# NSA attention stage: two heads scored together on the two 64-row halves of the PE array, the mask added in the vector engine's drain of PSUM, all three branches summed in one PSUM tile

**Profile.** One profiled execution on the slowest core, in us unless ns is written; L12 is line 12 of the kernel. 1 busy time (PEld: TensorE's weight loads), 2 busy tenths in 40 slices (PEclk: granted clock), 3 DMA queues, 4 the chain that ended last, 5 costly groups with the idle time before them and its releaser, 6 DMA issues. The chain is left out here.

```text
span 719.1 us, 16397 instructions; the slowest of 8 cores (707.9 to 719.1 us)
## 1 busy us (share of the span) xinstructions
PE 610.5 (85%) x7072; PEld 491.7 (68%) x7072; DVE 416.5 (58%) x647; ACT 299.8 (42%) x449; POOL 136.9 (19%) x108
## 2 busy tenths in 40 slices
PE   3999999997988797999857888868888568899997
PEld 3788788886975483677624777767777446678885
DVE  4751529545167623565377555445542559799995
ACT  5612110112237634434235454424532345687872
POOL 0122121225000201011054654434500000000000
PEclk9999999999999998999967999879997959999999
DMA  8430101114739570000003000110201049889990
GB/s 234 157 87 30 60 29 59 57 32 123 205 74 276 136 204 0 1 1 1 1 1 120 29 28 9 62 32 4 91 5 61 3 130 312 290 267 333 334 308 29
DMA packets 22534, 75.82 MB, mean 105 GB/s; under 512 B 2624, under 2 KB 3520, under 8 KB 22080
## 3 DMA queue, kind: packets, MB, share of 16 engines
q1 hardware_dynamic: 22320, 74.75, 33.8%
q10 hardware_dynamic: 144, 0.04, 0.0%
HBM read 73.21 MB, written 0.52 MB: 103 GB/s over the span
## 5 line engine op out<-in xcount | busy, mean ns | idle before, releaser
L331 PE MATMUL psum<-u,split 128*128 128x512 f32 (+1 forms) x248 | 93.5, 377 | 14.4 <-DVE u L386 11.1
L562 DVE TENSOR_TENSOR last_split<-kept,last_split 128x1024 fp32r<-128x1024 f32 x80 | 93.3, 1218 | 4.0 <-ACT last_split L557 4.0
L332 PE MATMUL psum<-u,split 128*128 128x512 f32 (+1 forms) x248 | 92.6, 373 | 0.0
L333 PE MATMUL psum<-u,split 128*128 128x512 f32 (+1 forms) x248 | 92.3, 372 | 0.0
L557 ACT ACTIVATE last_split<-kept 128x1024 fp32r<-128x1024 f32 x80 | 78.4, 1052 | 0.0
L277 ACT ACTIVATE split<-raw 128x1024 fp32r<-128x1024 f32 x16 | 17.0, 1061 | 119.3 <-PE psum L333 112.4
L262 POOL TENSOR_TENSOR split<-raw,split 128x1024 fp32r<-128x1024 f32 x16 | 40.4, 2525 | 133.6 <-ACT split L277 133.6
L331 PEld LDWEIGHTS psum<-u,split 128*128 128x128 f32 x248 | 47.4, 191 | 24.3 <-DVE u L386 11.1
L570 PE MATMUL psum<-last_split,own_split 128*128 128x512 f32 x144 | 57.7, 401 | 5.1 <-DVE own_split L2138 2.2
L572 PE MATMUL psum<-last_split,own_split 128*128 128x512 f32 x144 | 56.3, 391 | 0.0
L571 PE MATMUL psum<-last_split,own_split 128*128 128x512 f32 x144 | 56.1, 390 | 0.0
(11 more groups left out here) (306 smaller groups left out, 1309.1 us busy)
## 6 DMA issues: line engine op xcount, KB each, us to landing
kept<-w_last SPq DMA_DIRECT2D x80, 512.0 KB, 7.8
raw<-w_first SPq DMA_DIRECT2D x16, 512.0 KB, 3.8
raw<-w_own SPq DMA_DIRECT2D x12, 512.0 KB, 7.4
tiles_rk<-x SPq DMA_DIRECT2D x8, 512.0 KB, 11.3
attn_tiles<-w_own SPq DMA_DIRECT2D x6, 512.0 KB, 7.6
kept<-w SPq DMA_DIRECT2D x2, 1024.0 KB, 9.8
attn_tiles<-w_tok SPq DMA_DIRECT2D x1, 1120.0 KB, 9.9
tiles_rk<-w_own SPq DMA_DIRECT2D x2, 512.0 KB, 5.6
```

Of the source, the lines that this page charges most:

```text
L331: pe.matmul(out, W[:, s, 0, c, :], hi_of(U)[:, c, cols], start=c == 0, stop=False)
L332: pe.matmul(out, W[:, s, 0, c, :], lo_of(U)[:, c, cols], start=False, stop=False)
L333: last = pe.matmul(out, W[:, s, 1, c, :], hi_of(U)[:, c, cols], start=False, stop=c == KC - 1)
L562: dve.tensor_tensor(self.W[s][:, 1], self.raw[self.raw_slot(u)[0]], self.W[s][:, 0].bitcast(F32), ALU.subtract).then_inc(self.split[s], 1)
```

**Timings so far.**

| what | value |
|---|---|
| time of the kernel, median of 3 runs | 719.0 us |
| profiled execution, span of the slowest core (core 1) | 719.1 us |
| spans of the 8 cores | 707.9 to 719.1 us |
| `compress`, core 1 | 243 to 278 us |
| `attention`, core 1: first maximum to the last copy of its output | 278.2 to 357.0 us |
| 340.5 to 350.5 us: busy PE, DVE, ACT | 9.48, 4.12, 3.66 us |
| 345 to 358 us: busy PE, DVE, ACT | 9.65, 4.68, 2.41 us |
| DVE maximum of 128x640 and of 128x63 from PSUM (L993, L995) | 822 and 213 ns |
| DVE pass with a scalar over 128x512 floats in SBUF (L1502) | 0.42 us |
| DVE copy of four turned tiles, 128x512 (L1013) | 683 ns |
| ACT exponential of 128x640 and of 128x63 (L1038, L1040) | 792 and 306 ns |
| ACT copy of four turned tiles, 128x512 (L1044) | 598 ns |
| PE transposes (L962), 128x128 | 14 in 1.84 us |
| DVE reciprocal of 96x512, once in the stage (L1009) | 3339 ns |

**Task.**

```python
def masked_softmax(s, mask):
    s = jnp.where(mask, s.astype(jnp.float32), NEG_INF)
    return jax.nn.softmax(s, axis=-1) * mask
...
qh = rms_norm(q, q_gain)
k_cmp = rms_norm(compress_blocks(heads(kc), ...), k_gain[0])
k_slc = rms_norm(heads(ks), k_gain[1])
k_win = rms_norm(heads(kw), k_gain[2])
...
p_c = masked_softmax((qblk @ k_cmp.T) * scale, cmask);  o_c = p_c @ v_cmp
p_s = masked_softmax((qblk @ kg.T) * scale, smask);     o_s = p_s @ vg
p_w = masked_softmax((qblk @ kwin.T) * scale, wmask);   o_w = p_w @ vwin
...
out = o_c * sigmoid(g_c) + o_s * sigmoid(g_s) + o_w * sigmoid(g_w)   # per head
```

**Modification.** Scores: the keys are used as they lie in `NSA`, group 0 in rows 0 to 63 and group 1 in rows 64 to 127, with no padded copy. The gains of queries and keys are multiplied into three copies of the queries, one for each branch. The two heads of a pair are scored by matmuls of 64 rows each, issued alternately, into four PSUM banks. The mask matmuls are gone: one VectorE pass (`tensor_tensor_reduce`) reads the scores from PSUM, adds the mask, writes the negated sum to SBUF and leaves the row extreme. ScalarE takes the exponential from SBUF to SBUF, in place. VectorE then multiplies the probabilities by gate over row sum, in place, before they are turned. The values are the stationary operand now, 64 columns for each group, and the turned probabilities are streamed by them in 128 columns; all blocks of all branches add into one tile of PSUM, already the right way round. The three combining passes and the flip of the output are gone. Four pair steps take the place of eight units. Of seven groups of turned tiles for each pair, ScalarE copies six and VectorE one (before: four for each unit, two each). The window scores of the first pair move from the end of `compress` into `attention`.

The diff, cut; in `attention` the lines that are taken out are left out (they stand in the kernel above):

```diff
@@ -116,7 +115,9 @@
     k = np.arange(T)[None, :]
     whole = np.where((k <= q) & (k >= pad), 0.0, NEG)
     near = np.where((k <= q) & (q - k < 512) & (k >= pad), 0.0, NEG)[:, WIN_AT:]
-    return np.concatenate([whole, near], 1).astype(np.float32)
+    n = np.arange(CMP_W)[None, :]
+    blocks = np.where((16 * n + 31 <= q) & (16 * n >= pad) & (n < NCMP), 0.0, NEG)
+    return np.concatenate([whole, near, blocks], 1).astype(np.float32)
 
 
 @contextmanager
...
 
 
+CMP, SLC, WIN = range(3)
+
+
+def queries_of(NSA, kind):
+
+    at = T - (1 + kind) * OWN
+    return NSA[:, 0:PAIRS, at:at + OWN]
+
+
...
-            dve.tensor_scalar(GAIN, par(A, QG), HD ** -0.5, None, ALU.mult).then_inc(gain, 1)
+            dve.tensor_scalar(GAINS, par(A, KG, 3), par(A, QG), HD ** -0.5, ALU.mult, ALU.mult).then_inc(gain, 1)
             for u in range(1, N_UNITS):
                 stream.rest(dve, u)
                 if u == 6:
@@ -652,18 +662,19 @@
                                       ALU.mult).then_inc(normed, 1)
             dve.wait_ge(gain, 1)
             dve.wait_ge(turned, 1)
-            dve.tensor_scalar(NSA[:, 0:PAIRS, OWN_COLS], PS[:, 2, :].rearrange("p (j n) -> p j n", n=P), GAIN, None,
-                              ALU.mult)
-
-
-def compress(nc, A, WK, PS, NSA, KPAD, KPC, VC, masks_in, MASKS, IDENTB, w1_in, POS, W2, SUM_BY, GATES, RJ, SPREAD, spread_by, LORA, lora_in, R):
+            for kind in (CMP, SLC, WIN):
+                dve.tensor_scalar(queries_of(NSA, kind), PS[:, 2, :].rearrange("p (j n) -> p j n", n=P),
+                                  GAINS[:, kind:kind + 1], None, ALU.mult)
...
         @block.gpsimd
         def _(pool):
-            for b in range(2):
-                pool.memset(KPAD[64:128, 2 * b, :], 0.0).then_inc(zeros, 1)
-                pool.memset(KPAD[0:64, 2 * b + 1, :], 0.0).then_inc(zeros, 1)
-            pool.wait_ge(zeros, 4)
-            pool.tensor_copy(IDENTB, cst(A, "ident")).then_inc(ident_in, 1)
+            pool.memset(VC, 0.0).then_inc(empty, 1)
 
...
-            dve.memset(KPC, 0.0).then_inc(step, 1)
             dve.wait_ge(k_root, 1)
             dve.reciprocal(KR, KR).then_inc(step, 1)
-            dve.wait_ge(step, 3)
-            for g in range(2):
-                rows = slice(64 * g, 64 * g + 64)
-                dve.scalar_tensor_tensor(KPC[rows, g, :], PS[rows, 5, 0:NCMP], par(A, KG)[rows], KR[rows, :],
-                                         ALU.mult, ALU.mult)
+            dve.wait_ge(step, 2)
+            dve.tensor_tensor(KEYC, PS[:, 5, 0:NCMP], KR, ALU.mult)
 
@@ -770,16 +774,12 @@
                 pe.wait_ge(moved[v], 32)
                 kv = KV[:, v].rearrange("p g (n s) -> p (g n) s", s=16)
                 for p in range(16):
-                    last = pe.matmul(PS[0:BLOCKS, 2, v * CMP_HID:(v + 1) * CMP_HID], kv[:, 0:BLOCKS, p], W1[:, v, p, :],
+                    last = pe.matmul(PS[0:BLOCKS, 7, v * CMP_HID:(v + 1) * CMP_HID], kv[:, 0:BLOCKS, p], W1[:, v, p, :],
                                      start=p == 0, stop=p == 15)
                 last.then_inc(hidden, 1)
 
-            pe.wait_ge(ident_in, 1)
-            pe.wait_ge(masked, 1)
-            pe.wait_ge(zeros, 4)
-            pe.wait_ge(keys_in, 4)
             pe.wait_ge(clamped, 1)
-            scores_of_all(pe, PS, NSA, KPAD, IDENTB, MASKS, 0)
+            scores_of_all(pe, PS, NSA, 0)
             pe.wait_ge(gelu, 1)
             for v in range(2):
                 last = pe.transpose(PS[:, 4, v * 2 * PER:v * 2 * PER + BLOCKS], H[0:BLOCKS, v, :], cst(A, "ident")[0:BLOCKS, 0:BLOCKS])
@@ -791,7 +791,6 @@
                 last = pe.matmul(PS[0:NCMP, 6, g * HD:(g + 1) * HD], HT[:, 2 + g, :], W2[:, 1, :], start=True, stop=True)
             last.then_inc(out2, 1)
             pe.wait_ge(copied, 1)
-            scores_of_window(pe, PS, NSA, KPAD, IDENTB, MASKS, 0)
             pe.wait_ge(k_sq, 1)
             pe.matmul(PS[:, 7, 0:NCMP], cst(A, "blockones"), SQC, start=True, stop=True).then_inc(k_sum, 1)
 
@@ -800,12 +799,6 @@
             for n in range(N_UNITS):
                 j, h = divmod(n, 2)
                 act.activation(SQ[n], RJ[:, 4 + j, HALVES[h]], ACT.Square, scale=par(A, KK + 2 * j)).then_inc(squared, 1)
-            for b in range(2):
-                for g in range(2):
-                    rows = slice(64 * g, 64 * g + 64)
-                    at = WIN_AT if b else 0
-                    act.activation(KPAD[rows, 2 * b + g, at:T], NSA[rows, 4 + b, at:T], ACT.Copy,
-                                   scale=par(A, KG + 1 + b)[rows]).then_inc(keys_in, 1)
             act.activation(GATES, GATES, ACT.Tanh, scale=0.5)
             act.activation(RJ[0:64, 12, :], RJ[0:64, 12, :], ACT.Tanh)
...
 
 
-def scores_of_all(pe, PS, NSA, KPAD, IDENTB, MASKS, u):
-
-    j, g = divmod(u, 2)
-    for b in range(0, T, HALF):
-        cols = slice(b, b + HALF)
-        pe.matmul(PS[:, b // HALF, :], NSA[:, j, OWN_COLS], KPAD[:, g, cols], start=True, stop=False)
-        last = pe.matmul(PS[:, b // HALF, :], IDENTB, MASKS[:, cols], start=False, stop=True)
+SCORE_BANKS = 4
+
+
+def scores_of_all(pe, PS, NSA, j):
+
+    for b in range(T // HALF):
+        for g in range(2):
+            r = slice(64 * g, 64 * g + 64)
+            last = pe.matmul(PS[:, 2 * g + b, :], queries_of(NSA, SLC)[r, j], NSA[r, 4, HALVES[b]], start=True, stop=True)
     return last
 
 
-def scores_of_window(pe, PS, NSA, KPAD, IDENTB, MASKS, u):
-
-    j, g = divmod(u, 2)
+def scores_of_window(pe, PS, NSA, KEYC, j):
+
     for b in range(0, WIN_KEYS, HALF):
         w = min(HALF, WIN_KEYS - b)
-        out = PS[:, 2 + b // HALF, 0:w]
-        pe.matmul(out, NSA[:, j, OWN_COLS], KPAD[:, 2 + g, WIN_AT + b:WIN_AT + b + w], start=True, stop=False)
-        pe.matmul(out, IDENTB, MASKS[:, T + b:T + b + w], start=False, stop=True)
-
-
-def attention(nc, A, WK, PS, NSA, KPAD, KPC, VT, VC, MASKS, IDENTB, OUT, R, R_PARTS, SPREAD, SPREADB, RJ, LOW):
-
-
-
-    PT = WK.at(4096, 2, 14, P)
-    PB = WK.at(8192, 2, 1728)
-    at = 12416
-    NM = WK.at(at + 192, 2, 3)
-    L = WK.at(at + 198, 2, 3)
-    RL = WK.at(at + 204, 2, 3)
-    SC = WK.at(at + 210, 2, 3)
-    OT = WK.at(at + 216, 2, HD)
-    CMP, SLC, WIN = 0, 1, 2
-    S_slc = PS[:, 0:2, :].rearrange("p a n -> p (a n)")
-    S_win = PS[:, 2:4, :].rearrange("p a n -> p (a n)")
-    CMP_AT = WIN_KEYS
-    PB_WIN, PB_CMP = T, T + WIN_KEYS
+        for g in range(2):
+            r = slice(64 * g, 64 * g + 64)
+            pe.matmul(PS[:, 2 * g + b // HALF, 0:w], queries_of(NSA, WIN)[r, j], NSA[r, 5, WIN_AT + b:WIN_AT + b + w],
+                      start=True, stop=True)
+    at = WIN_KEYS - HALF
+    for g in range(2):
+        r = slice(64 * g, 64 * g + 64)
+        last = pe.matmul(PS[:, 2 * g + 1, at:at + NCMP], queries_of(NSA, CMP)[r, j], KEYC[r, :], start=True, stop=True)
+    return last
+def attention(nc, A, WK, PS, NSA, KEYC, VT, VC, MASKS, OUT, R, R_PARTS, SPREAD, SPREADB, RJ, LOW):
+    ROW = T + WIN_KEYS + P
+    PB = WK.at(0, 2, 2, ROW)
+    PT = [WK.at(4 * ROW, 28, P), WK.at(16 * 1024, 28, P)]
+    SMALL = [WK.at(20 * 1024 + 24 * n, 3, 2) for n in range(4)]
+    NM, L, RL, SC = SMALL
+    at = {SLC: 0, WIN: T, CMP: T + WIN_KEYS}
+    width = {SLC: T, WIN: WIN_KEYS, CMP: NCMP}
+    S = PS[:, 0:SCORE_BANKS, :].rearrange("p (g b) n -> p g (b n)", g=2)
     T_BANK = 4
...
+    O = PS[:, 7, :].rearrange("p (j n) -> p j n", n=OWN)
+    BLOCKS = ([(g, SLC, k) for g in range(2) for k in range(NQT)]
+              + [(g, WIN, k) for g in range(2) for k in range(WIN_AT // P, NQT)] + [(g, CMP, 0) for g in range(2)])
+    CHUNKS = [list(range(k, k + 4)) for k in range(0, len(BLOCKS), 4)]
     N_CHUNKS = len(CHUNKS)
...
+    FIRST = 4
+    scaled_for = [1, 1, 2, 2, 3, 4, 6]
+    BY = [int(k == 3) for k in range(N_CHUNKS)]
     PER = [BY.count(e) for e in range(2)]
...
+    def out_count(e, n):
+        j, k = divmod(n, N_CHUNKS)
+        return j * PER[e] + BY[:k + 1].count(e)
+    def column(g, kind, k):
+        return at[kind] + {SLC: k * P, WIN: k * P - WIN_AT, CMP: 0}[kind]
     with ExitStack() as ctx:
         sem = ctx.enter_context(cleared_semaphores(nc, "a_"))
...
+        scored_all, scored_win, drained, exped, inverse, unseen, factor, scaled, turned, product = (
+            sem(n) for n in ("scoredall", "scoredwin", "drained", "exped", "inverse", "unseen", "factor", "scaled",
+                             "turned", "product"))
         out_by = [sem("outact"), sem("outdve")]
...
+        norms, rounded, junk = sem("norms"), sem("rounded"), sem("junk")
         block = ctx.enter_context(nc.Block())
         @block.gpsimd
         def _(pool):
+            for x in range(2):
+                pool.memset(PB[:, x, :, at[CMP] + NCMP:ROW], 0.0).then_inc(junk, 1)
             pool.tensor_copy(LOW, RJ[:, 12, :])
             pool.tensor_copy(SPREADB, SPREAD)
...
         @block.tensor
         def _(pe):
...
+            def all_keys(j):
+                pe.wait_ge(drained, 6 * j)
```

(200 more changed lines are left out.)

88 lines of the change are left out of this document (7 added, 81 removed).

**Outcome.** The kernel now needs 3.4% less time.

The changed kernel takes 693.3 us (median of 4 runs, 692.67 to 693.67) against 719.35 us before on the same chip (4 runs): ratio 0.9657, 95% interval 0.962 to 0.9694, so 26 us less. The prediction was 694 us, 685 to 706.

A forecast was written before the change was run, and what follows sets the result against it. TensorE was taken to bound attention; pairs at 11 to 12 us against 18.4 save 27 us over four, less uncovered ends and the reciprocal, plus 1.4 from compression: net about 25, so 694 us, range 685 to 706.

The forecast's parts named there:

- TensorE bounds the stage before: Steady attention before the change: TensorE busy all of 10.0 us, VectorE 5.0, ScalarE 3.8; about 18.4 us for two heads.
- A pair's scores cost 3.6 us and its values 3 to 3.5: TensorE in attention: scores and masks fall from some 7.5 us to 3.6 for a pair, values from 7 to 3-3.5.
- the halving: Attention's value matmuls: two groups side by side should halve the 24.6 us of 208 old records, to 3-3.5 us a pair.
- VectorE 9.2 us and ScalarE 8.7 us for a pair: Attention: VectorE's drains 4.5, scaling 2.8, small factors 1.2, copy 0.7 us; ScalarE's exponentials 5.1, copies 3.6.
- The one price that had no row of its own: VectorE's masked drain in attention, priced by the old maximum: 1.22 us for 1024 columns, 4.5 us for a pair.
- 11 to 12 us for a pair, the reciprocal not counted: Attention: three engines nearly even, so handoffs show; 11 to 12 us allowed for a pair against 18.4.
- The 3.3 us reciprocal lies on VectorE's path: Attention: the 3.3 us reciprocal now lies on VectorE's path, set against the 27 us that four pairs save.
- The window scores that leave the compression stage give back 1.4 us: Compression stage: the window scores that leave it give back 1.4 us.
- The other side, TensorE held at its lower level: Attention: new handoffs hold TensorE's clock low, 10 us become 20 a pair, kernel about 724 us; slower given 0.03.
- Net about 25 us: Whole kernel: net saving about 25 us, all on the path that sets the end, since later stages wait for attention.
- first drains, last turn, values and copy: Start and end of attention: first drains and last turn, values and copy stand alone; no size given.

**Why the prediction was right, and which of its terms missed.**

The main cause: in attention, TensorE now runs two heads side by side on two halves of its array, and it was TensorE that set the pace there. The stage went from 78.0 to 53.3 us (mean of four cores), and with that running side by side taken away again (all scores on rows 0 to 63, values one group after the other, everything else as changed) it took 73.8 us. So 20.5 of the 24.7 us hang on it; everything else in the change (masks, combining passes and flips gone, longer vector passes put in) leaves 4.2. Such shares don't add up, since each depends on what else is there: in the kernel before, the masks alone were worth 5.8 us. Undone alone, the halves of the scores cost 10.9 us and the halves of the values 6.8; together they cost more than the sum, because each alone finds the same slack. On core 1 TensorE's busy time in the stage grows by 13.9 and by 9.7 us alone and by 23.5 together, and in each of the three cases some 3 us of it (3.1, 2.6, 3.0) fall where TensorE had been idle.

**TensorE bounds the stage before: right.** It was busy for all of 18.2 us in two heads, and taking only the mask matmuls out of the kernel before shortened the stage by 5.8 us; their durations gave 6.7 for all heads, some 6 without those of the first head, which are issued ahead of the stage.

**A pair's scores cost 3.6 us and its values 3 to 3.5: right.** Measured 3.4 and 3.4, by start times. On one half of the rows the scores take 6.4. For the scores the trace of before held a direct case, two 64-row matmuls of 512 columns that began 10 ns apart. For the two halves of columns there was none, so the halving was an assumption, and it held: 16 value matmuls take 1.90 us when the groups alternate and 3.26 when they don't.

**VectorE 9.2 us and ScalarE 8.7 us for a pair: a little high.** They were busy 8.3 and 7.7 in the plain period. The one price that had no row of its own, the vector pass that adds the mask and takes the row extreme, came out as assumed: 1220 ns for 1024 columns, where the maximum alone took 1224.

**11 to 12 us for a pair, the reciprocal not counted: too high.** From the first vector pass of one pair to that of the next it takes 10.5 us in a pair without the reciprocal. The three engines overlap better than I allowed: TensorE's busy 10.0 us fill all but half a microsecond. The period of 12.7 us holds the reciprocal, which the sum counted apart.

**The 3.3 us reciprocal lies on VectorE's path: right in kind, too large in size.** Its pair takes 2.2 us longer than the plain one: it fills the 2.0 us for which VectorE waits for ScalarE in a plain pair, and the scaling passes behind it take 1.1 us longer, since GpSimd works on its result meanwhile. Moved to the start of the stage, where VectorE waits for the first window scores, it left the stage 2.2 us shorter.

**The window scores that leave the compression stage give back 1.4 us: this term failed.** From the copy of the hidden layer to the first vector pass of attention it took 8.37 us before and 8.30 after. The reason is in ScalarE's timeline of before: while TensorE did those scores, ScalarE loaded the table for its next function.

```profile
274.25 1.28 ACT L818 ACT_TABLE_LOAD   x1
275.78 0.31 ACT L818 ACTIVATE work<-psum,base 128x63 f32<-128x63 f32 x1 [0.25 <-PE psum L796]
```

and after:

```profile
272.21 1.28 ACT L811 ACT_TABLE_LOAD   x1
273.51 0.32 ACT L811 ACTIVATE work<-psum,base 128x63 f32<-128x63 f32 x1
```

The square root waited 0.25 us for TensorE after the table was in, and that is all there was to win. The removed scores had been covered, and now stand uncovered, at half the clock, in attention, where VectorE waits 2.9 us for them.

**The other side, TensorE held at its lower level: it happens, but only at the start.** In the first 11 us of the stage the granted clock is 0.51. It was 1.00 from 267.70 to 272.75 us and fell while TensorE was idle for 5.8 us over the change of stage and VectorE's first passes over the scores. The stretch of that idle time and the one behind it (columns: length, busy PE, PEld, DVE, ACT, POOL; granted clock, DMA, GB/s):

```profile
272.75:278.54 5.79, 0.00 (x1) 0.01 (x1) 3.15 (x6) 4.03 (x7) 2.32 (x4) 0.55 0.01 3
278.54:286.00 7.46, 5.49 (x18) 2.78 (x20) 3.52 (x12) 3.63 (x11) 0.00 (x0) 0.50 0.00 0
```

From the second pair on it is 1.00, though TensorE still waits, once for 1.19 us:

```profile
312.79 1.35 PE L834 MATMUL psum<-attn_tiles 64*128 64x512 f32 x8 [1.19 <-DVE work L977]
```

So short handoffs didn't hold the clock down in this stage. Before, 7.3 us at the start stood at 0.58, behind waits of 2.5 and 1.9 us. The start is where added TensorE work is dear: with the mask matmuls put back the first period grew by 3.9 us, the next two by 1.4 each; with all scores on one half, by 5.9, then 2.2 and 1.3.

**Net about 25 us: the total is nearer than its terms.** The stage became 25.6 us shorter on core 1. Four plain pairs save 30.8 (18.2 less 10.5, four times) where 27 had been forecast. Against that stand 2.2 us for the reciprocal, 0.6 for the first period at the lower clock, and 2.4 for the end of the stage. From the last pair's first vector pass to the end it takes 18.9 us, 8.4 more than a plain pair; before, the whole stage was 6.0 longer than four times 18.2. The forecast named first drains, last turn, values and copy but gave them no size. Too small a saving for each pair, too large a reciprocal, an end left out and 1.4 us that never came nearly cancel, and that part of the agreement is luck.

The stage explains some 25 of the 26 us. The last one isn't pinned down: attention began 2.1 us earlier on core 1, but on the others between 2.9 us later and 6.7 us earlier, so the stages ahead of it differ from core to core and from run to run by more than what is to be explained.

**What to carry to other kernels.**

Before giving a stage shorter work, ask which engine sets its pace, and count what the others get in exchange: this change moved masks and scaling to VectorE, and it paid because TensorE had no slack and VectorE had half its time free. Mind the order of issue: the value matmuls ran side by side where neighbours used different halves of the columns, and the same matmuls in the other order lost 6.8 us of this stage. For the halves of the rows only the halves were taken away, not the order changed, so whether order matters there too isn't shown. Once an engine has been moved next to the limit, long passes that used to be hidden (here a reciprocal of 3.3 us) come onto the path, and a cheap place for them is where that engine waits for something else: moved there, it left the stage 2.2 us shorter. And work that is put where TensorE stands at its lower clock costs about twice as much: the large scores of a pair take 3.7 us there (283.32 to 287.03) and 1.9 later.

**What the hardware showed that was not expected.**

VectorE's scaling pass from SBUF to SBUF slows down while GpSimd works. Two of the scaling passes of 1024 columns take 1.42 us when GpSimd is idle; in the pair where GpSimd rounds the norms they take 2.56. VectorE and GpSimd of the changed kernel, from the timeline:

```profile
294.19 1.42 DVE L1000 TENSOR_SCALAR kept<-kept,work 128x1024 f32<-128x1024 f32 x2
...
307.89 2.56 DVE L1000 TENSOR_SCALAR kept<-kept,work 128x1024 f32<-128x1024 f32 x2
```

```profile
308.42 1.48 POOL L898 TENSOR_TENSOR work<-work 32x512 f32<-32x512 f32 x1
309.96 0.95 POOL L900 CAST work<-work 32x512 bf16<-32x512 f32 x1
```

With the reciprocal moved, the slow passes moved with GpSimd's work to the first pair (2.65 us for the same two), so it follows GpSimd and not the pair. The drain from PSUM, beside the same work, kept its 1.21 us. The Trainium skill, "SBUF — State Buffer", section "SBUF: two separate sides", says that GpSimd and VectorE share a pair of SBUF ports under an exclusive lock, VectorE when it runs an operation in a two-port mode or with two inputs in SBUF, and that whichever starts first has the pair for its whole instruction. The slow passes agree with that, if the scaling pass runs in such a mode, which no run here shows. GpSimd's own operations get longer as well, 1.48 us against 1.15 for the same subtraction without a scaling pass beside it.
